# Three layers' modulation moved from TensorE to GpSimd and ScalarE beside two MLPs, and a prologue that loads its first weights through one queue into a place of their own

## The chip, the cores and the metric

One core of one Trainium2 chip runs the whole program in one launch. The metric is device time in microseconds (us). Engines are called as in the profile: PE is TensorE (PEld its weight loads), ACT is ScalarE, DVE is VectorE, POOL is GpSimd, and SP is SyncE, which here only issues transfers from HBM.

## The reference, cut to what matters

512 latent tokens and 256 context tokens, 1024 features, pass through four layers in float32: two of a first block (attention of three kinds, then an MLP) and two of a second block (differential attention beside a Hyena convolution, then an MLP; a pooling mixer, then an MLP). Every layer L has a modulation, computed from a condition vector alone:

```python
mod = silu(c) @ w_mod[l] + b_mod[l]          # c: 1024, w_mod[l]: 1024 x 6144
sh1, sc1, g1, sh2, sc2, g2 = split(mod, 6)   # six parts of 1024
h = x * (1 + sc1) + sh1                      # before the mixer
x = layer_norm(ALPHA * x + g1 * mixer(h))
h = x * (1 + sc2) + sh2                      # before the MLP
x = layer_norm(ALPHA * x + g2 * (relu(h @ w_fc1) ** 2 @ w_fc2))
```

Context tokens have a condition of their own (`c_ctx`): the first block needs it for both layers, the second block only for parts 0 and 1 of its first layer. The last layer needs no context. A layer's weight for this, 1024 x 6144, is 25 MB: 48 tiles of 128 x 1024.

## The kernel before

**Dense products.** A weight tile is 128 x 1024 float32 (512 KB). SP loads it into one of four places `raw`; ACT copies it to a rounded high half (`act_tiles`, L486, three places `whi`); DVE subtracts to get the low half (`dve_tiles`, L496); PE makes eight steps of three products each (`pe_dense`, L592 and L596) into one of two PSUM banks, which alternate from tile to tile. 768 columns (latents and context) in layer 0's MLP, 512 in the later MLPs.

**An MLP** (`mlp`, L867) is 64 tiles in four quarters: eight tiles of fc1, then eight of fc2. After an fc1 tile ACT takes the relu out of the bank (L913), DVE squares (L933), ACT copies to the high half (L915), and DVE subtracts to the low half (L936). An fc2 tile waits for the eight halves in turn; its bank is added to the residual by DVE (L609). In what follows a *step* is one of these 64 tiles.

**The order of the work** is written out by hand in `tile_order` (L306): one list of weight tiles, modulation tiles and marks, which every engine goes through in order (`pe_tiles`, `act_tiles`, `dve_tiles`). Each engine works in order; whatever waits holds what is behind it. `hold` makes the conversion look one tile less far ahead.

**Modulation before.** All 192 modulation tiles (four layers of 48) are on PE. `fill` (L191) puts one behind a dense tile or an attention unit: four small matmuls with a 32-column operand `cond` that holds both conditions (L455), side by side in the array's four column groups, accumulated over eight tiles in half bank `b7`. At the end of a part ACT copies the row out (L476), PE turns it with two transposes (a *turn*, L464), and DVE adds the bias (L509) into `modt`, of which there are two, for odd and even layers. The tiles are loaded by SP into a ring of three places, `modw`.

**The prologue.** Parts 0 and 1 of layer 0 (16 tiles) must be there before the first dense product. SP sends three of them and then waits for PE to free a place (L434); the first four dense tiles stand behind the eleventh; the input `xT` goes in four pieces by ACT's queue, each sent when PE has finished a certain modulation tile (L541). Then `first_h` (L2912) waits for part 1's turn, ACT converts three dense tiles and starts on the first operand.

**The normalisations.** At the end of a mixer and of an MLP ACT takes a square root (L755); ACT loads its function table when the next function is in another table. The first block's mixers load the root's table early with a dummy root (L1944).

## Time and profile before

| | |
|---|---|
| time, median of 3 runs | 3200.91 us (3200.87 to 3203.59) |
| the profiled execution's own time | 3202.46 us |
| its span, first to last instruction | 3201.1 us |
| mean granted clock of PE | 0.969 of full |
| PE busy | 3015.2 us, 94% of the span |
| DVE, ACT, POOL busy | 1416.9, 1072.9, 310.8 us |
| read from HBM | 294.29 MB |

The stages, by the span's clock: prologue to 46 us, layer 0's projections and attention to 464, its output projection to 572, its MLP (with the end of the norm before it) to 1135, layer 1 from 1170 to 1960 with its MLP from 1552, the second block's mixer to 2390, its MLP to 2760, pooling to 2820 and the last MLP to 3195.

A busy time is a union of spans, so that matmuls that overlap count once. In the groups below a row's bracket tells how long the engine stood idle just before and what ended the idle time; "x" is a count.

### The profile page before, as it was taken

What the parts mean: (1) busy time and instruction counts of PE and PEld (TensorE: products, weight loads), DVE (VectorE), ACT (ScalarE), POOL (GpSimd) and SP (SyncE); (2) the same over time, 40 slices, a digit from 0 to 9 for tenths busy, and PEclk for the clock granted to TensorE, in tenths of its full rate; (3) what the DMA queues carried; (4) which work ended last, traced back from release to release, by engine and by line L of the source; (5) the groups of instructions that cost most, each with busy time, mean ns of one, the idle gap of its engine ahead of it and who ended that gap; (6) DMA issues with size and microseconds to landing.
All of it is one profiled execution on the core that took longest, in us unless ns stands there. A gap on an engine that the chain in (4) does not pass through costs nothing.

```text
span 3201.1 us, 41567 instructions
## 1 busy us (share of the span) xinstructions
PE 3015.2 (94%) x17128; PEld 2305.5 (72%) x17128; DVE 1416.9 (44%) x2184; ACT 1072.9 (34%) x1807; POOL 310.8 (10%) x334
## 2 busy tenths in 40 slices
PE   5989999999999988999999998998899999899998
PEld 3766657788888866766667776776567888678886
DVE  2555543423233345664444444545734444344433
ACT  3245441412122242553423335212533323342222
POOL 1012220300000030221201002000310000110000
PEclk7999999999999999999999999999999999899999
DMA  6312134222121222103343331432323332223222
GB/s 238 98 60 99 35 117 153 86 99 86 60 66 60 60 78 73 61 15 124 127 149 100 105 92 60 175 106 91 102 91 99 94 98 93 63 65 97 95 92 79
DMA packets 83876, 299.08 MB, mean 93 GB/s; under 512 B 9479, under 2 KB 11783, under 8 KB 83432
## 3 DMA queue, kind: packets, MB, share of 16 engines
q1 hardware_dynamic: 79200, 286.30, 27.6%
q10 hardware_dynamic: 4488, 10.12, 0.9%
q8 instruction: 137, 2.24, 0.3%
q14 instruction: 51, 0.42, 0.0%
HBM read 294.29 MB, written 2.10 MB: 93 GB/s over the span
## 4 chain that ended last, share of the span: by engine, by line
PE 88%; DVE 5%; ACT 4%; issue 2%; DMA 1%; POOL 1%; ACTq 0%; DVEq 0%; SPq 0%; POOLq 0%
PE bank L592 42%; PE bank L596 21%; PE bank L1013 4%; PE bank L455 3%; PE bank L1030 3%; PE bank L1074 3%; PE bank L2744 1%; PE bank L1852 1%; PE bank L1590 1%; DMA t<-in_mod 1%; PE bank L1474 1%; PE bank L1022 1%; ACT t L843 1%; ACT t L1112 1%; PE bank L653 1%
## 5 line engine op out<-in xcount | busy, mean ns | idle before, releaser
L592 PE MATMUL bank<-t 128*128 128x512 f32 (+1 forms) x6432 | 1756.8, 374 | 27.7 <-DVE t L2350 11.1
L592 PEld LDWEIGHTS bank<-t 128*128 128x128 f32 x6432 | 1113.0, 189 | 296.9 <-issue 70.1
L596 PE MATMUL bank<-t 128*128 128x512 f32 (+1 forms) x3216 | 1071.0, 372 | 5.3 <-POOL t L852 5.2
L596 PEld LDWEIGHTS bank<-t 128*128 128x128 f32 x3216 | 557.4, 189 | 125.7 <-POOL t L852 11.1
L486 ACT ACTIVATE t<-t 128x1024 fp32r<-128x1024 f32 x350 | 366.6, 1051 | 552.5 <-PE bank L596 496.5
L496 DVE TENSOR_TENSOR t<-t 128x1024 fp32r<-128x1024 f32 x350 | 430.6, 1234 | 265.9 <-ACT t L486 262.2
L609 DVE SCALAR_TENSOR_TENSOR t<-bank,t 128x512 f32<-128x512 f32 x192 | 129.7, 693 | 501.1 <-PE bank L596 482.7
L933 DVE TENSOR_TENSOR t<-t 128x512 f32<-128x512 f32 (+1 forms) x128 | 98.4, 768 | 336.5 <-ACT t L913 336.5
L913 ACT ACTIVATE t<-bank 128x512 f32<-128x512 f32 (+1 forms) x128 | 83.3, 651 | 419.3 <-PE bank L596 419.3
L1214 POOL TENSOR_SCALAR t<-t 128x768 f32<-128x768 f32 (+3 forms) x160 | 125.6, 788 | 575.6 <-DVE t L1182 575.6
L455 PE MATMUL bank<-t 128*32 128x256 f32 x1536 | 130.4, 418 | 29.2 <-DMA t<-in_mod 21.4
L1013 PE MATMUL bank<-t 64*128 64x384 f32 (+2 forms) x768 | 138.0, 478 | 13.8 <-ACT t L1291 4.6
L1030 PE MATMUL bank<-t 128*128 128x128 f32 x880 | 135.9, 284 | 14.9 <-DVE t L1168 6.8
L1030 PEld LDWEIGHTS bank<-t 128*128 128x128 f32 x880 | 96.6, 142 | 73.4 <-issue 37.9
L1157 DVE TENSOR_REDUCE t<-bank 128x1 f32<-128x768 f32 (+1 forms) x120 | 96.5, 846 | 106.0 <-PE bank L1022 76.7
L936 DVE TENSOR_TENSOR t<-t 128x512 fp32r<-128x512 f32 (+1 forms) x128 | 98.2, 767 | 96.3 <-ACT t L915 96.3
L1102 ACT ACTIVATE t<-bank 128x384 f32<-128x384 f32 (+1 forms) x160 | 73.5, 460 | 196.7 <-PE bank L1030 196.3
L677 ACT ACTIVATE t<-t 128x512 f32<-128x512 f32 (+1 forms) x64 | 43.8, 685 | 264.8 <-DVE t L609 181.5
L1112 ACT ACTIVATE t<-bank,t 128x768 f32<-128x768 f32 (+3 forms) x160 | 124.1, 780 | 9.3 <-DVE t L1154 3.9
L915 ACT ACTIVATE t<-t 128x512 fp32r<-128x512 f32 (+1 forms) x128 | 87.8, 686 | 108.4 <-DVE t L933 108.4
L852 POOL TENSOR_TENSOR t<-t 128x768 fp32r<-128x768 f32 (+1 forms) x24 | 39.9, 1661 | 734.4 <-ACT t L843 733.6
L1013 PEld LDWEIGHTS bank<-t 64*128 64x128 f32 x768 | 67.2, 192 | 58.4 <-issue 29.0
(289 smaller groups left out, 2275.0 us busy)
## 6 DMA issues: line engine op xcount, KB each, us to landing
t<-in_mod SPq DMA_DIRECT2D x192, 512.0 KB, 4.3
t<-in_l0fc SPq DMA_DIRECT2D x64, 512.0 KB, 3.5
t<-in_l1fc SPq DMA_DIRECT2D x64, 512.0 KB, 3.5
t<-in_s0fc SPq DMA_DIRECT2D x64, 512.0 KB, 3.5
t<-in_s1fc SPq DMA_DIRECT2D x64, 512.0 KB, 3.5
t<-in_mixin SPq DMA_DIRECT2D x24, 512.0 KB, 3.5
t<-in_l0in SPq DMA_DIRECT2D x12, 512.0 KB, 3.6
t<-in_l1in SPq DMA_DIRECT2D x12, 512.0 KB, 3.5
```

The lines of the kernel that those rows point to most:

```text
L455: ins = pe.matmul(b7.ap[32 * j:32 * j + 32, 0:256], cond[:, k, :], modw[:, i % NM, 256 * j:256 * j + 256], start=k == 0, stop=k == NK - 1)
L486: act.activation(whi[:, a % NS, :], raw[:, a % NR, :], ACT.Copy).then_inc(*up("act_whi", a))
L496: dve.tensor_tensor(wlo[:, a % NR, :], raw[:, a % NR, :], whi[:, a % NS, :].bitcast(F32), ALU.subtract).then_inc(*up("dve_wlo", a))
L592: pe.matmul(acc.ap[:, o:o + m], w[:, ws], Hh[:, k, o:o + m], start=k == 0 and w is hi, stop=False)
L596: ins = pe.matmul(acc.ap[:, o:o + m], hi[:, ws], Hl[:, k, o:o + m], start=False, stop=k == NK - 1)
L609: ins = dve.scalar_tensor_tensor(x[:, o:o + n], acc.ap[:, o:o + n], mcol(L, part, k, s), x[:, o:o + n], ALU.mult, ALU.add)
L933: dve.tensor_tensor(r2[m % 2][:, 0:n], a, a, ALU.mult).then_inc(*up("dve_asq", (name, e)))
L936: dve.tensor_tensor(Al[:, m, :], r2[m % 2][:, 0:n], Ah[:, m, :].bitcast(F32), ALU.subtract).then_inc(*up("dve_alo", (name, q, m)))
L1013: ins = pe.matmul(ps[side].ap[:, 512 * r + o:512 * r + o + m], g["q"][side](c), g["k"][side][:, k0:k0 + m], start=r not in begun, stop=last)
L1030: ins = pe.transpose(turns[r].ap[:, P * b:P * b + P], p[:, P * i:P * i + P], mat("ident"))
L1112: act.activation(keys_of(p, g), scores_of(ps[side], g), ACT.Exp, bias=row[:, 7:8], accum_out=row[:, 3:4]).then_inc(*ps[side].freed((tag, u ...
L1214: pool.tensor_scalar(x, x, stat(u, side)[:, 7:8], 1.0, ALU.mult, ALU.mult).then_inc(*up("pool_prob", (tag, u, side)))
```

## The change

- Layer 0's 48 tiles stay on PE. The first 16 get places of their own (`early`, 64 KB a partition, which the first mixer's buffers take over later), and everything of the prologue goes by SP's queue in one fixed order with no wait: 13 modulation tiles, two dense tiles, a piece of `xT`, three modulation tiles, three pieces of `xT`, two dense tiles. ACT converts two dense tiles rather than three ahead of the first operand.
- Layers 1 to 3 (144 tiles, 18 turns) leave PE. Their weights are stored transposed, so that a tile holds 128 outputs in the partitions and all 1024 inputs in a row. `conds` holds the four condition vectors spread over 128 partitions. A *job* is one tile: POOL multiplies it by the row `sil` = silu(c), in place, and ACT copies it in place with a row sum into a column of `modt`. A *condition job* starts each of the runs: ACT makes exp(-c) (`part is None` in the code), DVE adds one and takes the reciprocal over 1024 columns, POOL multiplies by c.
- MLP 0 carries layers 1 and 2: 132 jobs, of which four are condition jobs. The first MLP of the second block carries layer 3: 49 jobs, one a condition job. Jobs are spread evenly over steps 2 to 61 of the 64, after the step's own work on ACT; ACT sends the loads, three places, job i+2 behind job i. After a layer's last job POOL adds the biases, and `pool_mod` tells the readers.
- `modt` becomes four buffers; turns of layer 0's last part are asked for at unit 26 of its attention.

```diff
-        self.parts = [(L, part, k) for L in range(4) for part in range(6) for k in range(NK)]
+
+        self.parts = [(0, part, k) for part in range(6) for k in range(NK)]
...
-            if m % 4 != 3:
-                t.fill(1, upto)
-        t.need(L, 5)
-        if q == 3 and upto < 4:
-            t.need(upto, 1, 0)
         for m in range(NK):
             t.tile((name + "fc2", 8 * q + m))
-            if m % 4 != 3:
-                t.fill(1, upto)
...
-    t.tile((name + "in", 3))
+    t.tile((name + "in", 3), 0 if l else 1)
     t.tile((name + "in", 4), 1)
...
-    mods = ((4, 9, 8), (28, 32, 8)) if l else ((4, 13, 16), (20, 25, 8), (38, 48, 16))
+    mods = () if l else ((4, 13, 16), (20, 25, 8))
...
+        for i in range(13):
+            sp_mod(i)
+        sp_tile(0)
+        sp_tile(1)
+        sp_x(0)
+        for i in range(13, NE):
+            sp_mod(i)
+        for j in range(1, 4):
+            sp_x(j)
+        for i in range(2, NR):
+            sp_tile(i)
...
     def mod_at(L, part):
-        return b6.after(("turn", L, part))
+        return at("pool_mod", L) if L else b6.after(("turn", L, part))
...
+    def jobs_of(L, condition, s):
+
+        return [(L, condition, s, None, None)] + [(L, condition, s, part, m) for part in range(2 if s else 6) for m in range(NK)]
...
+        def act_job(i):
+            L, condition, s, part, m = jobs[i]
+            x = modw[:, i % NM, :]
+            if part is None:
+                ACTQ.wait_ge(*at(f"job_in{i % NM}", (name, i)))
+                if i:
+                    ACTQ.wait_ge(*at("pool_product", (name, i - 1)))
+                act.activation(sil[:, :], x, ACT.Exp, scale=-1.0).then_inc(*up("act_job", (name, i)))
+            else:
+                ACTQ.wait_ge(*at("pool_product", (name, i)))
+                act.activation(x, x, ACT.Copy, accum_out=modt[L][:, NK * part + m, s:s + 1]).then_inc(*up("act_job", (name, i)))
+
+            if i and i - 1 + NM < len(jobs):
+                ACTQ.wait_ge(*at("act_job", (name, i - 1)))
+                ACTQ.wait_ge(*at("pool_product", (name, i - 1)))
+                act_send(i - 1 + NM)
...
+        def due(step):
+            return range(*(len(jobs) * max(0, min(x - first, last - first)) // (last - first) for x in (step, step + 1)))
...
+                if jobs[i][3] is None:
+                    DVEQ.wait_ge(*at("act_job", (name, i)))
+                    dve.tensor_scalar(sil[:, :], sil[:, :], 1.0, 1.0, ALU.add, ALU.mult).then_inc(*up("dve_own"))
+                    DVEQ.wait_ge(*now("dve_own"))
+                    dve.reciprocal(sil[:, :], sil[:, :]).then_inc(*up("dve_job", (name, i)))
...
+                else:
+                    POOLQ.wait_ge(*at(f"job_in{i % NM}", (name, i)))
+                    pool.tensor_tensor(x, x, sil[:, :], ALU.mult).then_inc(*up("pool_product", (name, i)))
...
-        for j, i in enumerate((1, 3, 5, 6)):
-            ACTQ.wait_ge(*at("pe_mod", i))
-            act.dma_start(XTt[:, 2 * j:2 * j + 2, :], din["xT"][:, 2 * j:2 * j + 2, :]).then_inc(*up(f"x_in{j}", 0, 16))
-
...
+                None if l else jobs_of(1, 0, 0) + jobs_of(1, 1, 1) + jobs_of(2, 3, 1) + jobs_of(2, 2, 0))
...
+        return second_mlp(L, N, "pool", lambda: dve_rms_gain(3, "norm1_g", 1), jobs_of(3, 2, 0))
...
+        d[f"mod{L}"] = stack([w[:, P * j:P * j + P].T if L else w[P * (j % NK):P * (j % NK) + P, 1024 * (j // NK):1024 * (j // NK) + 1024]
+                              for j in range(48)])
```

In `act_mlp` and `dve_mlp` the step's jobs stand behind the step's own work in an fc1 step, and behind the conversion of tiles (and the norm's squares) in an fc2 step.

## Rows read from the trace of the kernel before

**Rows 1.** The page: busy time of each engine; the chain's shares by engine.

```profile
PE 3015.2 (94%) x17128; PEld 2305.5 (72%) x17128; DVE 1416.9 (44%) x2184; ACT 1072.9 (34%) x1807; POOL 310.8 (10%) x334
PE 88%; DVE 5%; ACT 4%; issue 2%; DMA 1%; POOL 1%; ACTq 0%; DVEq 0%; SPq 0%; POOLq 0%
```

**Rows 2.** Windows: length, busy PE, PEld, DVE, ACT, POOL, clock, DMA share, GB/s.

```profile
572.00:1135.00 563.00, 561.71 (x3260) 474.84 (x3259) 191.82 (x222) 137.94 (x162) 26.18 (x15) 1.00 0.23 75
...
2390.00:2760.00 370.00, 365.97 (x1560) 290.91 (x1560) 150.52 (x170) 118.80 (x153) 9.38 (x8) 0.99 0.30 94
```

**Rows 3.** Chain of the first 50 us: shares by line; a piece (start, us).

```profile
by line: DMA t<-in_mod 61.2%; PE bank L455 12.6%; DMA t<-in_vec 9.2%; ACT t L486 3.7%; ACT t L2928 2.4%; issue 1.9%; PE bank L592 1.5%; PE bank L464 1.4%; ACTq L547 1.2%; ACTq L546 0.9%; ACT t L476 0.8%; DVE t L554 0.7%; DVE t L509 0.5%; AC
...
33.96 9.01 DMA t<-in_mod
```

**Rows 4.** Window of the prologue: us, PE busy, PE clock, DMA share, GB/s.

```profile
34.00:42.00 8.00, 1.36 (x12) 0.50 1.03 416
```

**Rows 5.** Groups by line: the modulation's matmuls and the turns' transposes.

```profile
L455 PE MATMUL bank<-t 128*32 128x256 f32 x1536 | 130.4, 418 | 29.2 <-DMA t<-in_mod 21.4 <-DVE t L520 6.7 <-issue 0.5
...
L464 PE MATMUL bank<-t 128*128 128x128 f32 x48 | 10.8, 308 | 7.6 <-DVE t L1188 4.3 <-ACT t L1304 1.2 <-ACT t L476 1.2
```

**Rows 6.** ACT's timeline in fc1 of MLP 0 (start, us, operation, idle before).

```profile
607.54 0.81 ACT L913 ACTIVATE t<-bank 128x768 f32<-128x768 f32 x1 [5.13 <-PE bank L596]
609.37 0.85 ACT L915 ACTIVATE t<-t 128x768 fp32r<-128x768 f32 x1 [1.02 <-DVE t L933]
610.12 1.05 ACT L486 ACTIVATE t<-t 128x1024 fp32r<-128x1024 f32 x1
616.01 0.81 ACT L913 ACTIVATE t<-bank 128x768 f32<-128x768 f32 x1 [4.84 <-PE bank L596]
...
625.25 0.81 ACT L913 ACTIVATE t<-bank 128x768 f32<-128x768 f32 x1 [5.60 <-PE bank L596]
```

**Rows 7.** Chain by line, windows 405 to 464, 1256 to 1480, 2178 to 2325.

```profile
by line: PE bank L1030 19.8%; PE bank L1074 19.8%; PE bank L1013 18.7%; PE bank L1022 13.2%; PE bank L455 12.4%; issue 3.3%; DVE t L1157 3.2%; ACT t L1112 2.7%; DVE t L1168 2.7%; ACT t L486 1.6%; PE bank L464 1.5%; DVE t L1188 0.7%; ACT t L
...
by line: PE bank L1013 19.9%; PE bank L1030 16.5%; PE bank L1074 15.8%; PE bank L1852 8.1%; PE bank L1022 6.1%; PE bank L1590 4.8%; PE bank L455 3.5%; ACT t L1112 3.3%; issue 2.7%; DVE t L496 2.4%; DVE t L1151 2.3%; PE bank L1837 2.2%; PE b
...
by line: PE bank L2521 11.5%; PE bank L1013 10.2%; issue 9.3%; DVE t L1338 8.7%; ACT t L1291 8.4%; PE bank L2506 5.5%; POOL t L1429 4.3%; PE bank L455 4.1%; DMA t<-in_mod 2.3%; POOL t L1408 2.3%; PE bank L1244 2.2%; ACT t L486 2.1%; POOL t 
```

**Rows 8.** Timeline in the differential attention: the matmul behind a modulation tile.

```profile
2259.89 1.56 PE L1013 MATMUL bank<-t 64*128 64x384 f32 x8 [0.68 <-ACT t L1291]
```

**Rows 9.** POOL's products (ns, least, median, most), then timelines where DVE runs too.

```profile
L2007 POOL TENSOR_TENSOR t<-t x24: 1263/1288/1304, 2389.1 to 2831.0; 128x512 fp32r<-128x512 f32 x24
...
L852 POOL TENSOR_TENSOR t<-t x24: 1284/1836/1866, 568.5 to 1559.7; 128x768 fp32r<-128x768 f32 x16, 128x512 fp32r<-128x512 f32 x8
...
591.64 1.57 DVE L933 TENSOR_TENSOR t<-t 128x768 f32<-128x768 f32 x1
...
1644.82 1.20 DVE L496 TENSOR_TENSOR t<-t 128x1024 fp32r<-128x1024 f32 x1
1644.96 2.23 POOL L2230 TENSOR_TENSOR t<-t 128x512 f32<-128x512 f32 x1 [75.04 <-DVE t L2186]
```

**Rows 10.** A tile's landing; row sum's second instruction; reciprocal; table load.

```profile
t<-in_l0fc SPq DMA_DIRECT2D x64, 512.0 KB, 3.5
...
L1112 ACT ACTIVATION_READ_ACCUMULATOR t<-bank,t 128x1 f32 x160 | 31.5, 197 | 0.0
...
L1687 DVE RECIPROCAL t<-t x4: 4944/4947/4951, 92.7 to 1218.8; 96x768 f32<-96x768 f32 x2, 128x768 f32<-128x768 f32 x2
...
L1944 ACT ACT_TABLE_LOAD  x2: 1283/1283/1283, 468.5 to 1484.0; - x2
```

**Rows 11.** Windows at full and at half clock, columns as in rows 2.

```profile
296.00:303.00 7.00, 5.21 (x52) 4.22 (x50) 6.17 (x14) 4.52 (x10) 1.60 (x2) 1.00 0.27 75
303.00:310.00 7.00, 6.83 (x39) 4.31 (x41) 3.45 (x12) 3.13 (x10) 1.59 (x2) 0.51 0.26 77
2255.00:2265.00 10.00, 7.97 (x66) 5.36 (x62) 8.64 (x15) 5.42 (x14) 1.22 (x3) 1.00 0.28 102
```

More of the change, by code:

```diff
@@ L189, in finish_part, with fill @@
             self.finished.add((L, part))
-    def fill(self, n, upto):
-        while n and self.parts and self.parts[-1][0] <= upto:
+    def fill(self, n):
+        while n and self.parts:
             L, part, k = self.parts.pop()
@@ L201, in fill, with whole, need @@
             n -= 1
-    def whole(self, upto):
+    def whole(self):
         while self.parts and self.parts[-1][2]:
-            self.fill(1, upto)
-    def need(self, L, *parts):
+            self.fill(1)
+    def need(self, *parts):
         for part in parts:
-            while (L, part) not in self.finished:
-                if (L, part) in self.pending:
+            while (0, part) not in self.finished:
+                if (0, part) in self.pending:
                     self.finish_part()
                 else:
-                    self.fill(1, L)
+                    self.fill(1)
     def until(self, engine, name):
@@ L279, in piece @@
                 return
-    t.whole(l + 1)
+    t.whole()
     t.tile((name + "uv", 0))
@@ L294, in first_order @@
     assert not todo
-    t.need(l, 2)
-    for m in range(NK):
-        if m == 5:
-            t.need(l, 4, 3)
-        if m:
-            t.tile((name + "out", m))
-        t.fill(1 if l else 2, l + 1)
+    for m in range(1, NK):
+        t.tile((name + "out", m))
     t.mark((name, "ln1"))
-    mlp_order(t, name, l, l + 1)
+    mlp_order(t, name)
 def tile_order():
     t = Tiles()
-    t.need(0, 0, 1)
+    t.need(0, 1)
     t.mark("h0")
@@ new lines, in sp_tiles @@
+        sp_tile(0)
[7 more added lines that the diff above has]
+            sp_tile(i)
+        tiles = [(seq.freed_at(seq.keys[i - NR]), seq.place[seq.keys[i]], i, sp_tile) for i in range(NR, len(seq.keys))]
+        mods = [(seq.place[seq.mod_keys[i - NM]] if i >= NE + NM else -1, seq.place[seq.mod_keys[i]], i, sp_mod)
+                for i in range(NE, len(seq.mod_keys))]
@@ new lines, in sp_tiles, with sp_tile, sp_mod @@
+        for _, _, i, send in sorted(tiles + mods, key=lambda x: x[0:2]):
+            send(i)
+    def sp_tile(i):
+        key = seq.keys[i]
+        if i >= NR:
+            SPQ.wait_ge(*at("pe_tile", i - NR))
+        sp.dma_start(raw[:, i % NR, :], din[key[0]][key[1]]).then_inc(*up(f"tile_in{i % NR}", i, 16))
+    def sp_mod(i):
+        key = seq.mod_keys[i]
+        if i >= NE + NM:
+            SPQ.wait_ge(*at("pe_mod", i - NM))
+        sp.dma_start(mod_place(i), din[f"mod{key[1]}"][NK * key[2] + key[3]]).then_inc(*up(mod_sem(i), i, 16))
@@ L439, in pe_weights, with sp_x, mod_place, mod_sem @@
+    def sp_x(j):
+        sp.dma_start(XTt[:, 2 * j:2 * j + 2, :], din["xT"][:, 2 * j:2 * j + 2, :]).then_inc(*up(f"x_in{j}", 0, 16))
+    def mod_place(i):
+        return early[:, i, :] if i < NE else modw[:, (i - NE) % NM, :]
+    def mod_sem(i):
+        return f"early_in{i}" if i < NE else f"mod_in{(i - NE) % NM}"
     def pe_weights(key):
@@ L865, in updated_at, with mlp @@
         return token
-    def mlp(L, name, htag, ranges, Hh, Hl, after, centered, columns=None, beside=None, weights=None):
+    def mlp(L, name, htag, ranges, Hh, Hl, after, centered, columns=None, beside=None, weights=None, jobs=None):
         n = sum(r[1] for r in ranges)
@@ L903, in pe_mlp, with act_mlp @@
         pe_tiles((name, "end"))
-    def act_mlp(L, name, n, Ah, r1, r2, N, beside):
+    def act_mlp(L, name, n, Ah, r1, r2, N, beside, step):
         for q in range(4):
@@ L920, in act_mlp, with dve_mlp @@
                 beside(8 * q + m)
+                if step:
+                    step(16 * q + 8 + m)
         act_tiles((name, "end"))
-    def dve_mlp(L, name, htag, ranges, n, Ah, Al, r1, r2, N, columns, beside):
+    def dve_mlp(L, name, htag, ranges, n, Ah, Al, r1, r2, N, columns, beside, step):
         for q in range(4):
@@ L2008, in pool_second_h, with second_mlp @@
                                ALU.subtract).then_inc(*up("pool_hlo", (N.tag, k)))
-    def second_mlp(L, N, after, columns):
+    def second_mlp(L, N, after, columns, jobs=None):
         with ExitStack() as S:
@@ L2022, in second_mlp @@
             pool_second_h(N, work, Hh, Hl)
-            return mlp(L, f"s{L - 2}", N.tag, LAT, Hh, Hl, after, False, columns)
+            return mlp(L, f"s{L - 2}", N.tag, LAT, Hh, Hl, after, False, columns, jobs=jobs)
     def load(name, pairs):
@@ L2985, in program @@
     pool_prologue()
+    with ExitStack() as here:
+        early = sb(here, [P, NE, 1024])
     sp_tiles()
```

159 lines of the change are left out of this document (92 added, 67 removed).

## The prediction, made before the changed kernel was run

> **What bounds the kernel now.** I read the page's busy times first, then its chain, then the windows of the stages. PE is busy 94% of the span and holds 88% of the chain [rows 1], so the kernel is PE's own length, stage by stage: in MLP 0 (layer 0's MLP) PE works 561.7 of 563 us, while POOL works 26, ACT 138 and DVE 192 [rows 2]. The exception is the prologue. In the chain of its first 50 us the modulation's transfers hold 61.2%, 30.6 us, and the last of them alone 9.01 [rows 3].
>
> **The prologue: -15 us.** Before, SP waits for places and the first dense tiles and `xT` overtake modulation tiles; the last tile's transfer ends at 42.97 us (33.96 + 9.01) [rows 3]. After, what must land until modulation tile 15 is the vectors and matrices (222 + 256 KB by the transfers' list), 16 modulation tiles and two dense ones of 512 KB and a quarter of `xT` (768 KB): 10.7 MB. From 34 to 42 us, when SP's queue alone was moving, the rate was 416 GB/s with the DMA engines full [rows 4]. I take 410 for the whole and 2.6 us until it flows (an estimate): 10.7/0.41 + 2.6 = 28.7 us, 14.3 earlier. PE keeps up: 16 tiles at half clock are some 18 us of work from 7 us on. One conversion fewer (1.05 us [rows 6]) stands ahead of the first operand; DVE's second subtraction is then as late, so I take 0.7. The three other pieces of `xT` land 2, 4 and 6 us behind tile 15, ahead of their use by ACT. What comes late next is still this tile's own tail (PE, row copy, turn, DVE), unchanged. Bounds: -8 (the queue with deep backlog reaches only some 340 GB/s) to -16.
>
> **What leaves PE: -95 us.** 144 of the 192 tiles and 18 of the 24 turns go. The page's row says 130.4 us for all 192, 0.68 each [rows 5], but what a tile costs is read from cadence: in MLP 0 two relus with no modulation tile between them are 8.47 us apart (607.54, 616.01), with one 9.24 (625.25) [rows 6]. So 0.76 us each, where PE is dense. In dense stretches go 16 tiles of the output projection of layer 0, 16 of MLP 0, 8 and 8 around layer 1's attention, 16 of MLP 1, 20 beside the Hyena and query projections, 7 of the mixer's output: 91, times 0.76 is 69. Their 12 turns at 10.8/24 = 0.45 [rows 5] make 5.
>
> In attention 53 tiles go: 16, 16 and 21. There other engines also hold the chain, and the chain's share tells the most that a removal gives: 12.4 + 1.5% of 59 us in layer 0 (8.2), 3.5% of 224 in layer 1 with its turns some 0.9 more (8.7), 4.1 + 2.3% of 147 (9.4) in the second block's mixer, where 2.3% is a transfer that PE waited for [rows 7]; together 26. The least is what is left where something else ends late anyway: behind a tile of the differential attention the scores (L1013) still waited 0.68 us for ACT [rows 8], so that such a tile covers a wait. I take 21, nearer to the chain. Sum 95. The ends: 53 x 0.76 = 40 in attention with all turns gives 121; 10 in attention and a tenth less in the dense part gives 77. Copies of rows by ACT and bias adds by DVE go too, off the chain.
>
> **What MLP 0 gets: +35 us.** 132 jobs over 60 steps of 8.47 us: 508 us, 3.85 a job. A product on POOL takes 1.29 us at 512 columns and 1.84 at 768 [rows 9], by the straight line 2.4 at 1024. ACT's copy of 1024 columns takes 1.05 [rows 6], the row sum's second instruction 0.20 [rows 10]: 1.25. A tile lands 3.5 us after its issue [rows 10]. As job i+2 is sent with job i, two jobs need 0.35 + 3.5 + 2.4 = 6.25 us, 3.1 a job, if nothing is in the way: 410 us, covered.
>
> DVE is in the way. A DVE operation with both inputs in SBUF and a POOL operation exclude each other: POOL's 512-column product took 2.23 instead of 1.29 us when it met L496, begun 0.14 earlier; L933, 0.96 alone, took 1.57 behind a POOL operation [rows 9]. An fc1 step of 768 columns has three of these on DVE (0.96, 0.96, 1.2). I laid a late ACT's steps out (conversion 1.05, relu 0.81, square, copy 0.85, two jobs, each DVE operation waiting out the product in progress and the reverse): they alternate between 10.3 and 7.6 us, 9.0 in the mean against PE's 8.47. One step in five has three jobs, the third sent within the step, and takes 4 more. Five steps thus take 49 us against 42.4, a quarter's eight 10 more than PE. ACT may fall back by half of this, since the bank of an fc1 tile is wanted a tile later and the last half of a quarter near the end of the first fc2 tile; the rest, 5 a quarter, is PE's: 20 us. In fc2 steps DVE has one such operation, a pair takes about 7 us, and ACT catches up.
>
> A condition job holds ACT in order: exp, then DVE's reciprocal over 1024 columns (4.95 us at 768 [rows 10], so 6.6), then two products, together some 12 us, behind which the next relu and the next tiles' conversions are queued; PE waits for them. Two of the four fall in fc1 steps (jobs 0 and 66, steps 2 and 32): 5 us each and 2 to 3 of delay not made up before the quarter ends, 15. The others fall in fc2 steps, where conversions run two tiles ahead. Sum 35. Bounds: 8 (condition jobs alone) to 90 (every fc1 pair at 10.3, three-job steps at 14.3: 11.1 a step, 32 times 2.6 over PE, and the condition jobs' 6).
>
> **The second block's MLP: +6.** 49 jobs over 60 steps of 370/64 = 5.8 us [rows 2] are 7.1 us a job, twice the loop's need; the condition job (3 to 4) and a few late halves remain. Bounds 2 to 15.
>
> **Table loads: +2.6.** exp puts another table in ACT, and no early root follows, so the root at the end of both MLPs loads its own, 1.28 us [rows 10], on the norm's chain. At most some 5, if relu needs one too.
>
> **The clock: +3.** From 296 to 303 us PE was busy 5.21 of 7 us at full clock, and the next 7 ran at 0.51, of two levels the lower (1.2 GHz) [rows 11]. The 6.83 us that it was busy there cost some 3.4. In the differential attention (2255 to 2265) PE is busy 7.97 of 10 at full clock [rows 11], 1.28 of it by two tiles that go. I take one more fall; none to six is the bound. The Trainium skill ("TensorE: Matmul & The Clock Gate", section "What's actually happening") has the gate set by how busy PE has been recently, which speaks against taking fillers out; the trace agrees in that the fall came behind a thinner stretch, and by that rule the six falls would be the case.
>
> **Sum.** -15 - 95 + 35 + 6 + 3 + 3 = -63 on the profiled execution's 3202.5 us. The median of the runs is 1.55 below that: 3138.
>
> **Rivals.**
> 1. *Jobs nearly free.* For it: the loop's 3.1 against 3.85 us, and POOL idle 537 of 563 us [rows 2]. Against: the exclusion above. MLP 0 pays 8, not 35, the other MLP 3: 3108.
> 2. *The job loop sets MLP 0's pace, and the change is slower.* ACT takes each row sum in order ahead of the next relu, so if a job takes over 3.85 us on the mean PE waits from then on. For it: the three exclusions a step, each up to a whole product. Against: fc2 steps have one. The other terms leave 98 us (110 less 12), so it decides from (508 + 98)/132 = 4.6 us a job; at 4.9 MLP 0 grows by 139: 3242.
> 3. *The tiles were fillers.* PE's gaps stay open for others: 77 from PE and 8 in the prologue: 3163. For it: rows 8; against: the dense cadence [rows 6].
> 4. *The thinned stretches lose the clock*, six falls of 3.4 instead of one: 3155. For it: rows 11. Against: behind each fall PE has more to do and recovers.
> 5. *The prologue gains nothing*, since its transfers were full anyway: 3153. Against: rows 4, and the 30.6 us in the chain.
>
> **How the numbers follow.** Forecast 0.48 (its own range 3115 to 3160), rival 1 0.23, rival 2 0.10, rival 3 0.11, rival 4 0.04, rival 5 0.04. What a measurement of this kernel can tell from no change is about 0.2%, 6.4 us. All but rival 2 lie more than that below 3201. Of rival 2 a third lies near 4.6 us a job, within 0.2%: faster 0.90, same 0.03, slower 0.07. The range runs from 3085 (MLP 0 nearly free and 115 from PE) to 3185 (MLP 0 at 80).
>
> **What would show it.** The chain of the first 50 us: last transfer of a modulation tile ending near 29 us. MLP 0's window: L455 gone; ACT's relus 8.5 us apart in most steps, 9 to 10 late in an fc1 quarter, over 12 behind steps 2 and 32; waits of ACT for POOL's products. POOL's product: 2.4 us alone, 3.4 and more beside DVE. A table load ahead of the root in the ends of both MLPs. The forecast is wrong if relus stay at 8.5 throughout, if they run at 10 and more in fc2 quarters too, or if stages without jobs shrink by less than 0.6 us a tile.

## The result: 0.36% faster, where 2% was forecast

The changed kernel takes 3192.49 us (median of 6 runs) against 3202.25 us before in the same sessions: a ratio of 0.9964, 95% interval 0.9951 to 0.9978. The forecast was 3138 us with a range from 3085. The profiled execution took 3193.84 us.

The page's busy times and the chain's shares of the kernel after, to be read against [rows 1]:

```profile
PE 2938.5 (92%) x15940; PEld 2298.8 (72%) x15940; DVE 1619.0 (51%) x2154; ACT 1260.9 (39%) x2150; POOL 792.1 (25%) x528
PE 49%; DVE 6%; ACT 5%; issue 2%; POOL 1%; DMA 0%; ACTq 0%; DVEq 0%; POOLq 0%
```

PE has 77 us less work, and the span is only 9 us shorter: PE's share fell from 94 to 92%. The chain could not be followed to the start (its shares do not add up), but behind about 1160 us DVE and ACT stand in it beside PE.

Three windows after, with the columns of [rows 2]: MLP 0 from PE's first dense matmul to its last, the norm behind it up to layer 1's first dense matmul, and the second block's first MLP. The first two windows of the kernel before, cut the same way, follow:

```profile
536.70:1146.60 609.90, 561.10 (x3112) 488.73 (x3116) 330.50 (x218) 278.31 (x422) 377.09 (x153) 0.96 0.51 168
1146.60:1175.90 29.30, 11.90 (x69) 8.46 (x69) 12.45 (x28) 8.62 (x12) 2.72 (x6) 0.64 0.06 18
2362.00:2754.00 392.00, 370.74 (x1561) 290.95 (x1559) 215.68 (x172) 167.68 (x248) 134.73 (x58) 0.98 0.46 155
...
567.20:1130.80 563.60, 563.29 (x3244) 477.55 (x3245) 195.48 (x228) 141.83 (x168) 29.19 (x16) 1.00 0.23 74
1130.80:1146.50 15.70, 9.03 (x69) 6.68 (x68) 6.25 (x14) 3.36 (x6) 0.00 (x0) 0.88 0.11 33
```

MLP 0 is 46 us longer than before (609.9 against 563.6) and PE idles 49 us of it, where it idled 0.3; the norm behind it is 14 us longer (29.3 against 15.7), and the other MLP 22 (392 against 370). These stages hold the whole loss. DVE's busy time rose by 135 us in MLP 0 although it was given only the four condition jobs (29 us): that is time in which DVE's instructions stand still.

**The prologue** after, in windows (us, PE busy, PEld, DVE, ACT, POOL, clock, DMA share, GB/s), PE's last modulation tile, and the first conversion of a dense tile, which started at 45.66 us before:

```profile
4.00:12.00 8.00, 5.11 (x40) 1.20 (x40) 0.78 (x4) 0.22 (x1) 0.00 (x0) 1.00 1.03 413
...
20.00:28.00 8.00, 1.73 (x16) 0.20 (x8) 0.00 (x0) 0.00 (x0) 0.00 (x0) 0.82 1.02 410
...
30.66 1.08 PE L459 MATMUL bank<-t 128*32 128x256 f32 x8 [0.17 <-DMA t<-in_mod]
...
33.31 1.06 ACT L490 ACTIVATE t<-t 128x1024 fp32r<-128x1024 f32 x1 [1.05 <-DVE t L513]
```

The one queue moves 410 to 413 GB/s from 4 us on, near the 416 of [rows 4], and the first conversion comes 12.3 us earlier.

**In MLP 0** the jobs starve. Three of the long waits from 572 to 1135 us (engine, line, waited for: us in total, times, longest):

```profile
POOL t L597 <- DMA t<-in_mod: 174.0, 90, 13.4
ACT t L559 <- POOL t L597: 167.4, 74, 12.6
ACT t L1005 <- DVE t L1027: 108.1, 29, 5.7
```

and ACT's timeline over an fc1 step with three jobs, then POOL's over the same time (L1003 relu, L1005 high half, L559 row sum, L490 conversion of a weight tile, L547 a job's load, L597 product):

```profile
612.01 0.79 ACT L1003 ACTIVATE t<-bank 128x768 f32<-128x768 f32 x1
616.90 0.85 ACT L1005 ACTIVATE t<-t 128x768 fp32r<-128x768 f32 x1 [4.09 <-DVE t L1027]
616.91 0.33 ACTq L547 DMA_DIRECT2D t<-in_mod  x1
617.65 1.04 ACT L559 ACTIVATE t<-t 128x1024 f32<-128x1024 f32 x1
...
619.16 1.06 ACT L559 ACTIVATE t<-t 128x1024 f32<-128x1024 f32 x1 [0.38 <-POOL t L597]
619.17 0.33 ACTq L547 DMA_DIRECT2D t<-in_mod  x1
...
623.37 1.06 ACT L559 ACTIVATE t<-t 128x1024 f32<-128x1024 f32 x1 [3.06 <-POOL t L597]
...
625.37 0.79 ACT L1003 ACTIVATE t<-bank 128x768 f32<-128x768 f32 x1
...
612.66 6.47 POOL L597 TENSOR_TENSOR t<-t 128x1024 f32<-128x1024 f32 x2 [2.69 <-DMA t<-in_mod]
620.96 4.83 POOL L597 TENSOR_TENSOR t<-t 128x1024 f32<-128x1024 f32 x2 [1.83 <-DMA t<-in_mod]
```

The relus are 13.36 us apart here; in the step before, with two jobs, 8.80 (603.21 to 612.01). Two things are seen. ACT waits 4.09 us for the square. And the load of the third job is issued at 616.91, behind the square and the copy, though its place had been free since the row sum that ended at 611.2: POOL has it at 620.96 and ACT at 623.37.

**In the second block's MLP** nothing starves, and yet a step with a job is long. Its timeline over one step, DVE and POOL with ACT (L1027 square, L1030 low half, L500 a weight tile's low half):

```profile
2477.55 2.39 POOL L597 TENSOR_TENSOR t<-t 128x1024 f32<-128x1024 f32 x1 [10.02 <-DMA t<-in_mod]
2477.59 2.89 DVE L1027 TENSOR_TENSOR t<-t 128x512 f32<-128x512 f32 x1 [0.92 <-ACT t L1003]
2480.52 0.63 ACT L1005 ACTIVATE t<-t 128x512 fp32r<-128x512 f32 x1 [2.96 <-DVE t L1027]
2480.53 0.33 ACTq L547 DMA_DIRECT2D t<-in_mod  x1
2481.06 1.04 ACT L559 ACTIVATE t<-t 128x1024 f32<-128x1024 f32 x1
...
2482.09 1.04 ACT L490 ACTIVATE t<-t 128x1024 fp32r<-128x1024 f32 x1
...
2483.24 1.23 DVE L500 TENSOR_TENSOR t<-t 128x1024 fp32r<-128x1024 f32 x1 [1.37 <-ACT t L490]
2483.86 2.86 POOL L597 TENSOR_TENSOR t<-t 128x1024 f32<-128x1024 f32 x1 [3.92 <-DMA t<-in_mod]
2484.38 2.89 DVE L1027 TENSOR_TENSOR t<-t 128x512 f32<-128x512 f32 x1
```

From square to square it is 6.79 us: square 2.93 (with its signal), copy 0.54, row sum 1.03, conversion 1.15, the weight tile's low half 1.14. Squares 2.89 us long recur at 2494.71, 2501.50 and 2508.29, each behind a step in which a load was sent, and 19 of the stage's 32 squares take 2.8 us or more; alone the square takes 0.69 (no_jobs, below). It waits out a product each time: the load that is issued behind the copy (2480.53) has landed 3.3 us later, when POOL begins (2483.86), and the next square comes just behind (2484.38). Nothing in the program asks for this phase; the loop keeps it.

**The condition jobs** are among the longest pieces of the chain (start, us, what):

```profile
2389.95 6.56 DVE t L586
2396.67 3.16 POOL t L593
2399.90 2.73 POOL t L597
```

Reciprocal, condition product and the first row's product follow each other, and ACT waits for the last in order.

### The profile page after: what moved, and what is told of

Same layout as the page of the kernel before. It is cut to its first block, busy times and chain, and to the rows that moved or that the text cites. A ratio compares the mean times of both kernels' runs of the same rounds, so it can differ in the third digit from the quotient of the medians.

```text
span 3192.5 us, 39699 instructions
## 1 busy us (share of the span) xinstructions
PE 2938.5 (92%) x15940; PEld 2298.8 (72%) x15940; DVE 1619.0 (51%) x2154; ACT 1260.9 (39%) x2150; POOL 792.1 (25%) x528
## 4 chain that ended last, share of the span: by engine, by line
PE 49%; DVE 6%; ACT 5%; issue 2%; POOL 1%; DMA 0%; ACTq 0%; DVEq 0%; POOLq 0%
PE bank L675 24%; PE bank L679 12%; DVE t L1027 2%; PE bank L1111 2%; PE bank L2844 1%; PE bank L1128 1%; PE bank L1172 1%; PE bank L1572 1%; ACT t L490 1%; ACT t L926 1%; PE bank L1688 1%; ACT t L559 1%; PE bank L1950 1%; PE bank L2936 1%; PE bank L744 1%
## 5 line engine op out<-in xcount | busy, mean ns | idle before, releaser
L675 PEld LDWEIGHTS bank<-t 128*128 128x128 f32 x6432 | 1126.3, 192 | 350.5 <-issue 90.3
L500 DVE TENSOR_TENSOR t<-t 128x1024 fp32r<-128x1024 f32 x350 | 493.2, 1412 | 478.2 <-ACT t L490 477.3
L679 PEld LDWEIGHTS bank<-t 128*128 128x128 f32 x3216 | 562.1, 191 | 128.8 <-POOL t L935 10.6
L597 POOL TENSOR_TENSOR t<-t 128x1024 f32<-128x1024 f32 x176 | 459.1, 2615 | 389.5 <-DMA t<-in_mod 388.5
L490 ACT ACTIVATE t<-t 128x1024 fp32r<-128x1024 f32 x350 | 366.1, 1049 | 367.0 <-PE bank L679 308.1
L1027 DVE TENSOR_TENSOR t<-t 128x512 f32<-128x512 f32 (+1 forms) x128 | 181.3, 1417 | 154.1 <-ACT t L1003 153.9
L559 ACT ACTIVATE t<-t 128x1024 f32<-128x1024 f32 x176 | 184.9, 1051 | 175.5 <-POOL t L597 175.5
L1005 ACT ACTIVATE t<-t 128x512 fp32r<-128x512 f32 (+1 forms) x128 | 87.8, 686 | 250.4 <-DVE t L1027 250.4
L1030 DVE TENSOR_TENSOR t<-t 128x512 fp32r<-128x512 f32 (+1 forms) x128 | 121.9, 953 | 96.2 <-ACT t L1005 96.2
L1003 ACT ACTIVATE t<-bank 128x512 f32<-128x512 f32 (+1 forms) x128 | 82.5, 645 | 210.7 <-PE bank L679 209.5
L1128 PE MATMUL bank<-t 128*128 128x128 f32 x880 | 136.4, 285 | 15.7 <-DVE t L1266 6.5
L1128 PEld LDWEIGHTS bank<-t 128*128 128x128 f32 x880 | 97.2, 142 | 73.7 <-issue 33.6
```

The source lines that it names most:

```text
L490: act.activation(whi[:, a % NS, :], raw[:, a % NR, :], ACT.Copy).then_inc(*up("act_whi", a))
L500: dve.tensor_tensor(wlo[:, a % NR, :], raw[:, a % NR, :], whi[:, a % NS, :].bitcast(F32), ALU.subtract).then_inc(*up("dve_wlo", a))
L559: act.activation(x, x, ACT.Copy, accum_out=modt[L][:, NK * part + m, s:s + 1]).then_inc(*up("act_job", (name, i)))
L597: pool.tensor_tensor(x, x, sil[:, :], ALU.mult).then_inc(*up("pool_product", (name, i)))
L675: pe.matmul(acc.ap[:, o:o + m], w[:, ws], Hh[:, k, o:o + m], start=k == 0 and w is hi, stop=False)
L679: ins = pe.matmul(acc.ap[:, o:o + m], hi[:, ws], Hl[:, k, o:o + m], start=False, stop=k == NK - 1)
```

## The experiments

The theories: **A**, the product excludes DVE's square (A1: it counts because the square stands in the loop that ACT and DVE run in order; A2: DVE's lost time counts wherever it falls); **B**, ACT's row sums; **C**, the condition jobs; **D**, the loads beside the tile loads; **R** (called E in the earlier expectations), the turn of the three places. The table gives every run's median and, against the run with no jobs, how much longer its two MLPs are, worked out from the starts of ACT's 350 weight conversions in each trace (for MLP 0 from its first fc1 tile to the first tile of layer 1, for the second block's MLP to the first fc1 tile of the last MLP, with the pooling in it). With row sums in it MLP 0 comes out 4 to 5 us too long by this count, as layer 1's first tile is then converted later ahead of its use: from PE's first dense matmul of MLP 0 to layer 1's first, the changed kernel takes 81.4 us more than no_jobs.

| run | us | ratio to before, 95% interval | MLP 0 | second block's MLP |
|---|---|---|---|---|
| changed kernel | 3192.5 | 0.9951 to 0.9978 | +86.6 | +22.2 |
| no_jobs | 3089.9 | 0.9631 to 0.9659 | 0 | 0 |
| no_product | 3095.9 | 0.9651 to 0.9680 | +8.9 | +4.1 |
| no_rowsum | 3121.0 | 0.9726 to 0.9755 | +21.8 | +9.2 |
| psum_square | 3137.2 | 0.9775 to 0.9808 | +42.3 | +8.0 |
| gated | 3180.9 | 0.9916 to 0.9946 | +81.1 | +12.0 |
| fc2_mix | 3195.8 | 0.9966 to 0.9991 | +108.6 | +5.6 |
| sq_fc2 | 3199.6 | 0.9981 to 1.0004 | +105.2 | +5.6 |
| sq_gated_fc2 | 3198.6 | 0.9972 to 0.9997 | +101.1 | +7.5 |
| send_now | 3154.8 | 0.9832 to 0.9875 | +57.6 | +11.7 |
| sq_now | 3122.3 | 0.9732 to 0.9765 | +33.4 | +8.9 |
| sq_now_gated | 3126.0 | 0.9745 to 0.9774 | +31.0 | +9.4 |
| ring_prologue | 3205.0 | 0.9982 to 1.0014 | +76.5 | +25.1 |
| sq_now_nocond | 3098.8 | 0.9666 to 0.9695 | +13.9 | +2.5 |
| sq_now_even | 3126.7 | 0.9755 to 0.9788 | +30.9 | +8.8 |
| sq_now_silu | 3097.7 | 0.9660 to 0.9686 | +15.1 | +2.7 |

**1. No jobs.**

```diff
-                None if l else jobs_of(1, 0, 0) + jobs_of(1, 1, 1) + jobs_of(2, 3, 1) + jobs_of(2, 2, 0))
+                None)
...
-        return second_mlp(L, N, "pool", lambda: dve_rms_gain(3, "norm1_g", 1), jobs_of(3, 2, 0))
+        return second_mlp(L, N, "pool", lambda: dve_rms_gain(3, "norm1_g", 1))
```

> Left out: every job of the modulation of layers 1 to 3 (loads, products, row sums); its columns are filled with a constant. All theories: what the jobs cost comes back. Tile by tile, MLP 0 ran 61 us longer than before where the tiles that left it should have given about 11, and the second block's first MLP 23 us longer, so about 3097 us (3085 to 3105), 95 us under the changed kernel. If the lost gain was not in the jobs (the removed tiles were fillers of PE's waits anyway), it stays above 3150.

3089.9 us, 112.9 under the kernel before in the same session and 102.6 under the changed one. So the change saves 113 us and pays 103 of them back for the jobs; the tiles were no fillers. MLP 0 without tiles and jobs and the norm behind it, the windows cut as above:

```profile
533.50:1075.70 542.20, 540.26 (x3112) 475.44 (x3116) 196.06 (x224) 141.25 (x166) 30.05 (x16) 0.99 0.19 62
1075.70:1091.30 15.60, 9.05 (x70) 6.73 (x69) 6.34 (x14) 3.45 (x6) 0.00 (x0) 0.89 0.11 34
```

PE is dense again at full clock; its relus come 8.32 us apart. So MLP 0 of the changed kernel loses 67.7 us in its dense stretch, 46.9 of them as idle PE and 20.8 because the same matmuls keep PE busy longer (561.1 against 540.3, the mean clock 0.96 against 0.99), and 13.7 more in the norm behind it (29.3 against 15.6).

**2. Jobs without products, jobs without row sums.**

```diff
 # no_product
-                ACTQ.wait_ge(*at("pool_product", (name, i)))
+                ACTQ.wait_ge(*at(f"job_in{i % NM}", (name, i)))
                 act.activation(x, x, ACT.Copy, accum_out=...)
...
-                    pool.tensor_tensor(x, x, sil[:, :], ALU.mult).then_inc(*up("pool_product", (name, i)))
 # no_rowsum
-                act.activation(x, x, ACT.Copy, accum_out=...)
```

> Left out: GpSimd's products of the weight rows (not the four of the conditions); ScalarE sums the loaded rows as soon as they have landed. Theory A (VectorE's square waits out a GpSimd product at almost each fc1 step, so the products are the cost): most of the 95 us comes back, 3115 us (3100 to 3130), and the square is back at 0.7 to 1.0 us. Theory B (ScalarE's own row sums and its in-order waits are the cost): little comes back, 3170 us or more. Theory D (the loads beside the tile loads): no change, 3190 us.

> Left out: ScalarE's row sums (the columns are a constant); loads, products and ScalarE's sends in their order stay. Theory A: the products still meet the square, 3165 to 3190 us, VectorE's square stays at a mean of 1.3 us or more. Theory B: the row sums with their 1.25 us a job were the cost, 3110 to 3130 us.

Without products 6 us of the 103 are left: D is out, since all 181 jobs' loads, 95 MB, still run. Without row sums 31 are left. Neither A alone (it expected little gain from the second) nor B alone holds: each, taken out, gives back most. Without row sums the squares still collide (mean 2209 ns in MLP 0, 1369 in the second block's MLP), and most of the time comes back all the same. The loop of 6.79 us says why. Less the square's 2.2 us of waiting it is 4.59, less the row sum it is 5.76, and PE's step in that MLP is 5.60 (no_jobs): the first brings the loop under PE, the second close to it. Costs in series below another engine's pace are nearly free until their sum passes it.

**3. The square from PSUM.**

```diff
-                dve.tensor_tensor(r2[m % 2][:, 0:n], a, a, ALU.mult).then_inc(*up("dve_asq", (name, e)))
+                dve.tensor_tensor(r2[m % 2][:, 0:n], acc_of[key].ap[:, 0:n], a, ALU.mult).then_inc(*acc_of[key].freed(key, "dve"))
```

> VectorE's square is made of the PSUM bank times its relu in place of the relu twice, so only one operand comes from SBUF; the same numbers. Theory A, if it is two SBUF operands that make VectorE wait for GpSimd: the square falls from a mean of 1.42 us to about 1.0 us, the subtraction behind it still waits; 3150 us (3125 to 3175). Theory B, or if one SBUF operand is enough to wait: 3190 us, and each bank is held longer by the square.

3137.2 us, 55 less. DVE's groups from 572 to 1135 us (busy, mean ns), the square of the changed kernel and then of this run:

```profile
L1027 DVE TENSOR_TENSOR t<-t 128x768 f32<-128x768 f32 x29 | 69.0, 2381 | 8.1 <-ACT t L1003 7.9
```

```profile
L1028 DVE TENSOR_TENSOR t<-bank,t 128x768 f32<-128x768 f32 x29 | 27.5, 948 | 17.9 <-ACT t L1004 17.9
L1031 DVE TENSOR_TENSOR t<-t 128x768 fp32r<-128x768 f32 x30 | 48.2, 1608 | 27.4 <-ACT t L1006 27.4
```

With one operand from PSUM the square runs at its own 0.95 us whatever POOL does; the low half, two operands from SBUF, still waits (1608 ns against 958 in no_jobs), and so does a weight tile's low half (L500, 2041 against 1237). The Trainium skill ("SBUF — State Buffer", section "Who interferes with whom") says that a VectorE instruction with two SBUF inputs contends with a GpSimd instruction that reads SBUF, and one with at most one, outside the 2-port perf modes, does not; these two rows agree.

**4. GpSimd waits for the step before.**

```diff
+                    S = step_of(i)
+                    if 0 < S % 16 < 8:
+                        POOLQ.wait_ge(*at("dve_alo", (name, S // 16, S % 16 - 1)))
                     pool.tensor_tensor(x, x, sil[:, :], ALU.mult)...
```

> One wait is added to the changed kernel: in an fc1 step GpSimd begins the product of a job that is due there only when VectorE has finished the step before (its subtraction), so it no longer begins just ahead of the square. Same products, same row sums, same places. Theory A1 (the loss is that the product stands in the loop relu, square, copy, row sum, conversion that ScalarE runs in order): the square falls to a mean near 1.0 us, the wait moves to the subtraction that makes the low part of a tile, which has a tile of lead; 3115 us (3100 to 3140). Theory A2 (VectorE simply loses 2.4 us a job whichever of its operations waits): 3170 to 3190 us.

3180.9 us: outside A1's range and inside A2's, but the two MLPs differ. In the second block's MLP it did as A1 says: the square's mean fell from 1989 to 1027 ns and the excess from 22.2 to 12.0 us. In MLP 0 it changed little (the square's mean 2216 ns against 2278), since the product there is late already. POOL's group from 572 to 1135 us (idle before, by releaser):

```profile
L603 POOL TENSOR_TENSOR t<-t 128x1024 f32<-128x1024 f32 x127 | 329.4, 2603 | 174.9 <-DMA t<-in_mod 171.5 <-DVE t L1036 2.9
```

POOL waits 171.5 us for loads and 2.9 for the new condition. So MLP 0 has a second cause, the loads' turn.

**5. Other places for the jobs: one in an fc1 step, three in an fc2 step of MLP 0; only fc2 steps in the second block's MLP.** The second and third runs add the square from PSUM, the third the wait of experiment 4.

```diff
-            return range(*(len(jobs) * max(0, min(x - first, last - first)) // (last - first) for x in (step, step + 1)))
+            FC1, FC2 = (1 if name == 'l0' else 0), (3 if name == 'l0' else 1)
+            w = [0 if x < first or x >= last else FC1 if x % 16 < 8 else FC2 for x in range(64)]
+            return range(*(len(jobs) * sum(w[0:x]) // sum(w) for x in (step, step + 1)))
```

> Only the places of the jobs change: in MLP 0 the jobs fall one to an fc1 step and three to an fc2 step (before 2.2 in each), in the second block's first MLP all 49 in fc2 steps. Theory A1: without jobs in its fc1 steps the second block's MLP is 2 to 5 us longer than with no jobs at all, in place of 27 us; MLP 0 20 to 35 us longer than with no jobs, in place of 78 us; 3125 us (3105 to 3150). Theory A2, the sum of the products' time decides: 3180 to 3200 us, and by rival E (three places: product 2.4, row sum 1.25 and landing 4 us give 2.6 us a job, so three in a step of 8.0 us are at the limit) MLP 0 gets longer in its fc2 steps instead.

> The square from PSUM and the places of the jobs of the run before (one and three a step in MLP 0, fc2 alone in the second block's MLP) together. If both act on the one loop, the gains do not add up: 3115 us (3100 to 3130); if they add up fully (55 and some 65 us) the floor of the run with no jobs, 3090 us, is reached.

> The square from PSUM, the places of the jobs one and three a step, and GpSimd's wait for the step before. Theory A1: the subtraction too is now out of the product's way, 3105 us (3095 to 3120), within 10 us of the run without row sums' and products' cost; if the wait only delays the product that ScalarE then waits for, 3125 us or more.

The second block's MLP came out near A1's 2 to 5 us (+5.6). MLP 0 got worse (+108.6, where A1 had 20 to 35), and the first run's 3195.8 us lies in A2's range, while E had MLP 0 longer in its fc2 steps. The other two, 3199.6 and 3198.6, met no branch of their expectations: the square from PSUM, worth 55 us before, gave nothing. The eight fc2 steps of each of MLP 0's first three quarters took 81 to 92 us between conversions (64 with no jobs), and their 26 or 27 jobs came 3.4 to 4.0 us apart by their row sums, condition jobs among them, where a step of 8.32 us leaves 2.8 to each of three. That is the turn of the places, R. It is seen, with no square in the way, in an fc2 step of the changed kernel, ACT's timeline and then POOL's:

```profile
635.74 1.06 ACT L559 ACTIVATE t<-t 128x1024 f32<-128x1024 f32 x1 [1.96 <-POOL t L597]
635.74 0.34 ACTq L547 DMA_DIRECT2D t<-in_mod  x1
...
642.37 1.06 ACT L559 ACTIVATE t<-t 128x1024 f32<-128x1024 f32 x1 [1.19 <-POOL t L597]
...
639.93 5.75 POOL L597 TENSOR_TENSOR t<-t 128x1024 f32<-128x1024 f32 x2 [0.89 <-DMA t<-in_mod]
```

The load of job i+2 is issued with the row sum of job i (635.74), its product begins 4.2 us later, its row sum at 642.37: 6.63 us for two jobs, 3.3 a job. My 2.6 us counted three under way, but the place of job i+2 has been free since the row sum of i-1, and only the order of ACT's instructions holds the send back. So I take this for the limit of all three runs in place of the square; these places were not run with earlier sends.

**6. The load sent as soon as its place is free.**

```diff
-            if i and i - 1 + NM < len(jobs):
-                ACTQ.wait_ge(*at("act_job", (name, i - 1)))
-                ACTQ.wait_ge(*at("pool_product", (name, i - 1)))
-                act_send(i - 1 + NM)
+            for j in [i - 1] * (i > 0 and jobs[i - 1][3] is None) + [i] * (part is not None):
+                if j + NM < len(jobs):
+                    ACTQ.wait_ge(*at("act_job", (name, j)))
+                    ACTQ.wait_ge(*at("pool_product", (name, j)))
+                    act_send(j + NM)
```

> ScalarE sends the load into a job's place right behind that job's own row sum, no longer behind the row sum of the job after it. Theory R (in MLP 0 the ring of places is the limit: as sent before, only two jobs are under way, and landing 4.0 us, product 2.6, row sum 1.25 make 7.8 us for two, 3.9 us a job, 8.6 us for the 2.2 jobs of a step): with three under way 2.6 us a job, MLP 0's excess over the run with no jobs falls from 89 us to 25 to 45 us, the second block's stays near 22 us; 3147 us (3125 to 3165). Theory A1 alone (the square in ScalarE's loop): 3180 us or more.

> The sends of the run before and the square from PSUM. By R and A1 together the two causes are apart (the ring in MLP 0, the square in both MLPs): 3105 us (3095 to 3120). If they are one, it is no better than the better of the two alone, 3137 us.

> As the run before, and GpSimd begins an fc1 step's product only behind VectorE's subtraction of the step before. Now that the loads land early the wait has something to hold back; the subtraction too is free of the product: 3102 us (3093 to 3115). If holding the product back makes ScalarE wait for it, 3120 us or more.

3154.8 us alone, as R expected in sum, with MLP 0's excess at 57.6 us (above the 25 to 45) and the second block's halved rather than unchanged. With the square from PSUM 3122.3, just over the range for two causes and well under the 3137 for one. The waits from 572 to 1135 us with the early sends alone:

```profile
POOL t L598 <- DMA t<-in_mod: 124.4, 57, 13.1
ACT t L559 <- POOL t L598: 109.6, 62, 12.5
```

POOL's wait for loads fell by 50 us and ACT's for products by 58; MLP 0 gained 29. The two causes are apart, though not additive: 38 and 55 us alone, 70 together. The added wait of POOL gave nothing on top (3126.0): the low half's mean in MLP 0 fell only from 1608 to 1408 ns and ACT's waits for products stayed near 106 us, so that run does not tell whether the low half is on the path. In the second block's MLP the early sends moved the exclusion off the square by themselves; DVE's groups there, square and low half, in the changed kernel and then with early sends:

```profile
L1027 DVE TENSOR_TENSOR t<-t 128x512 f32<-128x512 f32 x32 | 63.7, 1989 | 17.0 <-ACT t L1003 17.0
L1030 DVE TENSOR_TENSOR t<-t 128x512 fp32r<-128x512 f32 x32 | 28.0, 874 | 22.3 <-ACT t L1005 22.3
...
L1028 DVE TENSOR_TENSOR t<-t 128x512 f32<-128x512 f32 x32 | 28.7, 897 | 18.9 <-ACT t L1004 18.9
...
L1031 DVE TENSOR_TENSOR t<-t 128x512 fp32r<-128x512 f32 x32 | 54.3, 1697 | 22.4 <-ACT t L1006 22.4
```

The sum is nearly the same (2594 against 2863), but the low half is outside the loop, and the excess halved (22.2 to 11.7): A1, not A2.

**7. The prologue of before in the changed kernel.**

```diff
-    NR, NS, NM, NE = 4, 3, 3, 16
+    NR, NS, NM, NE = 4, 3, 3, 0
...
-        for j in range(1, 4):
-            sp_x(j)
+        for j, i in enumerate((1, 3, 5, 6)):
+            ACTQ.wait_ge(*at("pe_mod", i))
+            act.dma_start(XTt[:, 2 * j:2 * j + 2, :], ...)
```

> The changed kernel with the prologue of before: the first 16 weight loads go through the three places, the loads of x are issued by ScalarE behind the products. By the tile times the new prologue gave 12.3 us at the first tile: 3204 us (3200 to 3209). By the rival that the prologue gains nothing: 3192 us.

3205.0 us, 12.5 more than the changed kernel, with its first conversion at 48.91 us against 33.31. The single runs spread from 3185 to 3209, so the end is known to some 10 us (in the profiled execution MLP 0 alone was 10 us shorter than in that of the changed kernel); the 15.6 us at the first conversion is plain.

**8. What is left: condition jobs or three-job steps.**

```diff
 # sq_now_nocond
-                    dve.reciprocal(sil[:, :], sil[:, :]).then_inc(*up("dve_job", (name, i)))
 # sq_now_even
+            FC1, FC2 = 5, 6
```

> Left out: VectorE's reciprocals of the four condition jobs, each 6.55 us in order with ScalarE and GpSimd waiting. If the condition jobs cost what the forecast put on them (15 us in MLP 0 and 3 behind it), 3107 us (3102 to 3112); if they are nearly covered, as the run without the rows' products suggests (5 us for everything but the products), 3119 us (3115 to 3123).

> The run with early sends and the PSUM square, its jobs placed so that no fc1 step of MLP 0 has three (two in each, 2.4 in an fc2 step). If the five three-job fc1 steps hold what is left at 3 to 4 us each: 3106 us (3100 to 3112). If not: 3122 us, within 5.

The edit takes out five reciprocals, four in MLP 0 and one in the second block's MLP. They hold 23.5 of the 32 us that were left, more than either expectation; the three-job steps hold nothing once loads are early (3126.7). My second reading in that expectation, from the run without products, was wrong. There too ACT waited for a condition's product ahead of its next send (27.2 us in three waits), and the run was still only 6 us over no_jobs; but ACT had no rows' products to wait for beside it. That this is why the same chain costs more with them is not shown.

**9. A complete kernel without that chain.**

```diff
-                act.activation(sil[:, :], x, ACT.Exp, scale=-1.0).then_inc(*up("act_job", (name, i)))
+                act.activation(sil[:, :], x, ACT.Silu).then_inc(*up("act_job", (name, i)))
...
-                    dve.reciprocal(sil[:, :], sil[:, :]).then_inc(*up("dve_job", (name, i)))
...
-                    pool.tensor_tensor(sil[:, :], x, sil[:, :], ALU.mult).then_inc(*up("pool_product", (name, i)))
```

> A complete kernel: the run with early sends and the PSUM square, with each condition job made by one silu of ScalarE in place of its exp, VectorE's two operations and GpSimd's product. If the condition jobs' chain through VectorE was the 23 us, 3099 us (3094 to 3107), within 15 us of the run with no jobs; if ScalarE's table load and wait were it, 3115 us or more.

3097.7 us, 0.9673 of the kernel before and 3% under the changed one, 8 us above the run with no jobs. MLP 0 of this kernel, with every job in it, and the norm behind it, the windows cut as above:

```profile
531.80:1076.70 544.90, 542.80 (x3108) 476.63 (x3108) 261.25 (x214) 289.24 (x426) 375.93 (x154) 0.99 0.58 189
1076.70:1099.50 22.80, 12.52 (x69) 8.92 (x68) 9.13 (x24) 6.17 (x9) 0.00 (x0) 0.63 0.08 23
```

POOL is busy 376 of 545 us and ACT 289, and PE idles 2: the jobs do fit beside the MLP. The profiled execution is 13 us above that of no_jobs: 2.7 us stand in this dense stretch, 7.2 in the norm behind it (22.8 against 15.6) and 2.7 in the second block's MLP. What makes them was not tried.

## Why the prediction was wrong

**The savings were right in sum, partly by luck.** Prologue and PE were put at -15 - 95 = -110; no_jobs measured -112.9. The prologue gave 12.3 at the first conversion between the two traces (15.6 by undoing it), as the last modulation tile was there at 30.66 us and not at 28.7. Layer 1's MLP, which carries no jobs, gave 14.4 us for its 16 tiles and two turns, near the dense cadence. MLP 0 gave 21.4 without jobs where 13 were forecast: its dense step without a tile takes 8.32 us there and 8.47 before, over 64 steps, for a reason that no run shows. The mixers and their projections gave 63 together where the same terms make 70. (The upper end for PE, 121, comes to 117 by its own terms.) Rivals 3 and 5 fall.

**The step that failed is the price of the jobs:** 35 us in MLP 0 against 87 (81 by PE's matmuls), 6 in the second block's MLP against 22. The mechanisms stood in the forecast (the exclusion on DVE, ACT's order, the condition chain); their sizes were off, in three terms, and a fourth was left out.

1. *A job's turn, 3.1 us "if nothing is in the way", against the 3.85 that were free.* Its size was near (6.63 us for two where 6.25 were worked out, since ACT's queue landed a tile in 4.0 us and not in the 3.5 of [rows 10]). Wrong was to take it as cover: the send stands in ACT's order behind the square and the copy, so a stalled square delays the next loads too, and what I priced once is paid twice. "In fc2 steps ACT catches up" failed for the same reason: a pair takes 6.6 of 8.3 us there, so a step gains 1.7 at most, and a step with three needs 9.9. Early sends alone are worth 38 us.
2. *The exclusion laid out by hand, 9.0 us a step in the mean.* Fc1 quarters two to four took 78.5 to 84.3 us between conversions (69.1 in no_jobs), 9.8 to 10.5 a step. The layout let steps alternate between a bad phase and a good one. In the trace the square's mean in MLP 0 is 2.28 us against 0.96 alone, so most squares meet a product; in the second block's MLP the rows show the phase come back with ACT's sends.
3. *The second block, "twice the loop's need", 2 to 3 us beside the condition job.* A mean over jobs is no argument where one step must hold a whole loop: the loop of a step with a job is 6.79 us against PE's 5.60, however few such steps there are.
4. *What a starved PE loses besides.* The forecast has nothing for the half clock within MLP 0 (20.8 us) and, behind the table load, nothing for the norm that comes late (13.7): ACT's last row sum waits 6.43 us for its product, begins 0.7 us behind PE's last dense matmul, and the norm's last squares stand behind it.

The condition jobs, 15 + 3 in the forecast, hold 23.5 by their reciprocals alone (experiment 8): low, but near. The table loads came as forecast, 1.28 us ahead of the root in both MLPs, but the 2.6 us for them were not paid. At the end of MLP 0 ACT still waited 2.21 us for DVE behind the load, and in the second block's MLP the root begins 1.94 us after the operation ahead of the load does, as in no_jobs, which has no load there.

**The clock** did not fall six times more in the thinned stretches: with the tiles gone and no jobs its mean outside the MLPs is 0.97, 0.97 and 0.96 (layer 0, layer 1, the second block's mixer), before 0.97, 0.98 and 0.97. The forecast's one fall more is within that. It fell in MLP 0 instead, behind PE's gaps, here at the step with three jobs (columns of [rows 2]):

```profile
617.00:625.00 8.00, 5.58 (x33) 4.67 (x31) 2.17 (x1) 4.56 (x8) 6.08 (x3) 1.00 0.66 200
625.00:633.00 8.00, 2.19 (x7) 1.91 (x8) 5.27 (x3) 4.25 (x8) 3.18 (x2) 0.55 0.33 114
```

So rival 4 falls. That the gate goes by how busy PE has been recently, the rule of the Trainium skill ("TensorE: Matmul & The Clock Gate", section "What's actually happening") that I had put beside it, agrees with these two rows, at another place than I looked at.

**Rival 2** (the job loop sets MLP 0's pace, deciding from 4.6 us a job) was closest in mechanism: from the first condition job (570.06 us) to the last row sum (1148.41) the 132 jobs took 4.38 us each, over the 3.85 that were free and under the 4.6 at which the change would lose. Rival 1, jobs nearly free, is what experiment 9 reaches, with other code. I gave rival 2 0.10 since I took DVE's three exclusions a step as its only cause; the loads' turn, the cause beside it, stood in my own sum as a number that seemed to leave room.

## What to carry to other kernels

Work given to idle engines is priced by the loop that it joins, not by their idle time: write down the loop of one step in order over all engines, with what the new work excludes, and compare it with the pace of the engine that sets the end. Count places by how many loads are really under way, from the instruction that frees a place to the one that sends into it, and let nothing stand between them. Where two engines exclude each other, feed the operation inside the loop from the other memory, and leave the collision to one that has a tile of lead.

## What was not expected of the hardware

The collision of product and square is not random: in the second block's MLP the same 2.89 us recur in one step after another, because the send, the landing and the product repeat with the step. Moving one send moved the collision from the square (1989 to 897 ns) to the low half (874 to 1697 ns). And a 1024-column reciprocal holds DVE for 6.55 us, a 1024-column silu holds ACT for 1.06; the run with five silus in place of the five reciprocal chains ended 24.6 us earlier (3097.7 against 3122.3).
